# Values projected with features on the partitions and turned by a DMA, in an eight-core hybrid decoder layer

## The chip, the cores and the metric

One Trainium2 chip, eight cores; each core computes one of eight sequences by itself. The metric is the device time in microseconds of the slowest core. The kernel's time is the median of several executions; the profile is of one execution, on its slowest core.

## The reference, cut to what matters

```python
for l in range(DEPTH):                                  # DEPTH = 1
    xn = rms_norm(h, mix_norm[l])
    proj = jnp.einsum("bsd,dp->bsp", xn, w_in[l]) + b_in[l]
    q, k, v, cb, cc, cx, ga, gc = jnp.split(proj, splits, axis=-1)
    attn = sliding_window_attention(q, k, v, sinks[l])   # 8 heads, 2 kv heads of 64, window 128
    conv = cb * causal_depthwise_conv(cc * cx, conv_w[l])
    merged = (jax.nn.sigmoid(ga) * jnp.einsum("bsc,cd->bsd", attn, w_attn_branch[l])
              + jax.nn.sigmoid(gc) * jnp.einsum("bsc,cd->bsd", conv, w_conv_branch[l]))
    h = h + jnp.einsum("bsd,de->bse", merged, w_out[l])
    hn = rms_norm(h, ffn_norm[l])
    up = causal_depthwise_conv(jnp.einsum("bsd,df->bsf", hn, w_up[l]), ffn_conv_w[l])
    gate, val = jnp.split(up, 2, axis=-1)
    h = h + jnp.einsum("bsf,fd->bsd", jax.nn.silu(gate) * val, w_down[l])
return rms_norm(h, final_norm)
```

x is 8 x 4096 x 1024 in float32; v has 128 columns (2 kv heads of 64). The matmuls run in bf16 with float32 sums.

## The kernel before

A core takes its 4096 tokens as eight tiles t = 0 to 7 of T = 512 tokens (L = 7 is the last), each in four blocks s of 128. First the mixer runs over all eight tiles with its weights in SBUF, then the FFN over all eight. The engines have a program each, in a written order, tied by semaphores.

TensorE's order in a mixer tile: the projections q0 to q3 and k (`project`, L348: 8 matmuls that add up to features x 512 tokens in one PSUM bank), then v, then `scores(t, 0)` (L360, 4 matmuls), then for c = 0 to 3 the conv projections cx, cc, cb of that c, `scores(t, c + 1)` (c < 3), and `pv(t, c)` (L380, 8 matmuls: 4 with values, 4 for the sums of the weights). Then come the gates with the two branches (L457, L462), and the output projection (L389). The eight PSUM banks are handed out in exactly this order, round and round (`psum_order`): a group may start when what lay in its bank eight places earlier has been read (`bank_free`). So the bank of cc(t, 1) is that of cb(t, 0), which is free when VectorE has done `convT` of c = 0 (L728, semaphore convT_done).

v is projected in the other orientation: 32 matmuls of 128 x 128 (L439) with blocks of the normed input nT as weights, tokens on the partitions, as `pv` wants it. VectorE adds the bias and writes Vt (L700).

ScalarE in that stretch: evicts q0 to q3 (L559) and k (L564), then the four exponentials of `scores(t, 0)` (L540) with a table load ahead of the first, then cx(t, 0) (L573). VectorE: the normed rows of h of the tile before (`h_rows`, L666), the add for Vt, `mask(t, 0)` (L646, after the four exponentials), then for c = 0 cc * cx (L710), the convolution (L717, L722) and L728, then `mask(t, 1)` and the attention rows (L734).

SyncE's queue in tile t: four `store_h`, four `store_hn` of tile t - 1, four `load_x` of tile t + 1 (L928), and late in the tile four DMA transposes `turn_x` (L940), each of which turns 128 x 1024 bf16 into nT. GpSimd loads weights by its own DMA queue: the mixer's in tile 0, and from the start of tile L on the FFN's (L794, 512 KB each).

Of the kernel before, what the change touches and what calls it, by code (L numbers as in the profile page):

```python
# [8 lines left out]
BF16 = mybir.dt.bfloat16  # L9
# [4 lines left out]
T = 512  # L14
# [91 lines left out]
def build_nc(ntiles):  # L106
# [15 lines left out]
    with ExitStack() as ctx:  # L122
# [37 lines left out]
        QT = sb("QT", [128, 4, T], BF16)  # L160
        KT = sb("KT", [128, 128 + T], BF16)
        Vt = sb("Vt", [128, 5, 128], BF16)
        CX = [sb("CX%d" % i, [128, T + 2], F32) for i in range(2)]
        place_a = place[0]
        AC = sb("AC", [128, 8, T], BF16)
# [34 lines left out]
        sq_done = newsem("sq_done")  # L200
        x0a_done = newsem("x0a_done")
        qk_done = newsem("qk_done")
        exp_done = newsem("exp_done")
        ln_done = newsem("ln_done")
        rcp_done = newsem("rcp_done")
# [39 lines left out]
        wd_in = [newsem("wd_in%d" % i) for i in range(len(WD_LOADS))]  # L245
        x_in = [newsem("x_in%d" % i) for i in range(8)]
        h_out = [newsem("h_out%d" % i) for i in range(8)]
        nT_in = [newsem("nT_in%d" % i) for i in range(4)]
        hn_out = [newsem("hn_out%d" % i) for i in range(4)]
        hn_in = newsem("hn_in")  # L250
# [38 lines left out]
        def out_slot(t, s):  # L289
            return (4 * t + s) % 6, (4 * t + s) // 6  # L290

        def bank_free(pe, key):

            u = USE[key]
            if u < 8:
                return
            old = ORDER[u - 8]
            kind, t = old[0], old[1]
            if kind == "nx":
                pe.wait_ge(nT0_done, old[2] + 1)  # L300
            elif kind == "q":
                pe.wait_ge(qk_done, 5 * t + old[2] + 1)
            elif kind == "k":
                pe.wait_ge(qk_done, 5 * t + 5)
            elif kind == "v":
                pe.wait_ge(v_done, t + 1)
            elif kind == "sc":
                pe.wait_ge(exp_done, n_exp(t, old[2], old[3], old[4]))
            elif kind == "cx":
                pe.wait_ge(cx_done, 4 * t + old[2] + 1)  # L310
            elif kind == "cc":
                pe.wait_ge(ccx_done, 4 * t + old[2] + 1)
            elif kind == "cb":
                pe.wait_ge(convT_done, 4 * t + old[2] + 1)
            elif kind == "pv":
                pe.wait_ge(attn_done, 4 * t + old[2] + 1)
            elif kind == "dn":
                pe.wait_ge(ln_done, 4 * t + old[2] + 1)
            elif kind == "ga":
                pe.wait_ge(sig_done, 16 * t + 2 * old[2] + 1)  # L320
            elif kind == "gc":
                pe.wait_ge(sig_done, 16 * t + 2 * old[2] + 2)
            elif kind == "ab":
                pe.wait_ge(gm_done, 16 * t + 2 * old[2] + 1)
            elif kind == "vb":
                pe.wait_ge(gm_done, 16 * t + 2 * old[2] + 2)
            elif kind == "wo":
                pe.wait_ge(h_done, 8 * t + 2 * old[2] + old[3] + 1)
            elif kind == "dd":
                pe.wait_ge(dd_done, 8 * t + 2 * old[2] + old[3] + 1)  # L330
            elif kind == "up":
                j, half = divmod(old[2], 2)
                pe.wait_ge(ut_done, 88 * t + 4 * j + 2 + half + 1)


        def tensor_program(pe):
# [27 lines left out]
            def pv(t, qb):  # L364
                gq = 4 * t + qb
                pcs = [1] if gq == 0 else [0, 1]
                k = qb % 2
                pe.wait_ge(mk_done, gq + 1)
                pe.wait_ge(v_done, t + 1)
                if t > 0:  # L370
                    pe.wait_ge(kvh_done, 2 * t)
                for kind in ("pv", "dn"):
                    key = (kind, t, qb)
                    b = USE[key] % 8
                    bank_free(pe, key)
                    for kv in range(2):
                        for n_, pc in enumerate(pcs):
                            i = pc * 2 + kv
                            lhs = Vt[:, qb + pc, kv * 64:(kv + 1) * 64] if kind == "pv" else ones64[:, :]
                            ins = pe.matmul(ps[kv * 64:(kv + 1) * 64, b * 512:(b + 1) * 512], lhs,  # L380
                                            PT[k][:, i * 512:(i + 1) * 512], start=n_ == 0, stop=n_ == len(pcs) - 1)
                    ins.then_inc(full(key)[0], 1)
# [42 lines left out]
            for t in range(ntiles):  # L425
# [4 lines left out]
                        pe.wait_ge(nT_in[s], 16 * t)  # L430
                for it in range(5):
                    project(t, it)
                ap = weights(t, 5)
                key = ("v", t)
                b = USE[key] % 8
                bank_free(pe, key)
                for s in range(NSUB):
                    for kc in range(8):
                        ins = pe.matmul(ps[:, b * 512 + s * 128:b * 512 + (s + 1) * 128], nT[:, kc, s * 128:(s + 1) * 128],  # L439
                                        ap[:, kc * 128:(kc + 1) * 128], start=kc == 0, stop=kc == 7)  # L440
                ins.then_inc(full(key)[0], 1)
                scores(t, 0)
                for c in range(4):
                    for it in range(6 + 3 * c, 9 + 3 * c):
# [53 lines left out]
        def scalar_program(act):  # L498
# [54 lines left out]
            for t in range(ntiles):  # L553
# [8 lines left out]
                if t > 0:  # L562
                    act.wait_ge(kvh_done, 2 * t - 1)
                act.activation(out=KT[:, 128:128 + T], in_=bank(("k", t)), func=AF.Identity, bias=cc(C_BIAS + ITEMS[4][2]),  # L564
                               scale=1.0).then_inc(qk_done, 1)
                scores(t, 0)
                for c in range(4):
                    act.wait_ge(*full(("cx", t, c)))
# [67 lines left out]
        def vector_program(dve):  # L636
# [54 lines left out]
            for t in range(ntiles):  # L691
                if t == 1:
                    dve.wait_ge(g2_in, 16)
                if t > 0:
                    for s in range(NSUB):
                        h_rows(t - 1, s)
                dve.wait_ge(*full(("v", t)))
                if t > 0:
                    dve.wait_ge(kvh_done, 2 * t)
                dve.tensor_tensor(out=Vt[:, 1:5, :], in0=bank(("v", t)).rearrange("p (s n) -> p s n", s=4),  # L700
                                  in1=cc(C_BV, 128).unsqueeze(1).to_broadcast([128, 4, 128]), op=ALU.add).then_inc(v_done, 1)
                mask(t, 0)
                for c in range(4):
                    cx = CX[c % 2]
# [80 lines left out]
        def gpsimd_program(pool):  # L785
# [47 lines left out]
            for t in range(ntiles):  # L833
                if t == L:
                    for j in range(3):
                        load_up(j)
                for c in range(4):
                    cx = CX[c % 2]
                    n = 4 * t + c
                    if n >= 2:  # L840
                        pool.wait_ge(cvt_done, 3 * (n - 1))
                        pool.wait_ge(hs_done, n)
                    pool.tensor_copy(out=cx[:, 0:2], in_=cxh[:, c, :]).then_inc(hp_done, 1)
                    pool.wait_ge(ccx_done, n + 1)
                    pool.wait_ge(hp_done, n + 1)
                    pool.tensor_copy(out=cxh[:, c, :], in_=cx[:, T:T + 2]).then_inc(hs_done, 1)
                    if t == L:
                        for j in {0: (), 1: (3,), 2: (4, 5), 3: (6,)}[c]:
                            load_up(j)
                for c in range(8):  # L850
                    if t < L and 2 <= c <= 5:
                        root("x", t + 1, c - 2)
                    pool.wait_ge(gm_done, 16 * t + 2 * c + 2)
                    if t > 0 and c == 0:
                        pool.wait_ge(*full(("wo", t - 1, 3, 1)))
                    pool.tensor_tensor(out=mergedT[:, c, :], in0=tmp[2 * c % 6][:], in1=tmp[(2 * c + 1) % 6][:],  # L856
                                       op=ALU.add).then_inc(mg_done, 1)
                    if t < L and c == 0:
                        pool.wait_ge(*full(("dn", t, 3)))
                        pool.wait_ge(qk_done, 5 * t + 5)  # L860
                        pool.wait_ge(v_done, t + 1)
                        pool.tensor_copy(out=KT[:, 0:128], in_=KT[:, T:T + 128]).then_inc(kvh_done, 1)
                        pool.tensor_copy(out=Vt[:, 0, :], in_=Vt[:, 4, :]).then_inc(kvh_done, 1)
                    if t == L:
                        for j in {0: (7, 8, 9), 1: (10, 11), 2: (12,), 3: (13, 14)}.get(c, ()):
                            load_up(j)
                for s in range(NSUB):
                    root("h", t, s)
# [52 lines left out]
        def sync_program(sp):  # L921
# [14 lines left out]
            def turn_x(t, s):  # L936
# [2 lines left out]
                sp.wait_ge(*full(("gc", t - 1, 7)))  # L939
                sp.dma_start_transpose(out=nT[:, :, s * 128:(s + 1) * 128], in_=xsb[s][:]).then_inc(nT_in[s], 16)  # L940

            def store_hn(t, s):
                sp.wait_ge(*normed("h", t, s))
                r0 = t * T + s * 128
# [2 lines left out]
            def load_hn(t):  # L947
                if t > 0:
                    sp.wait_ge(*full(("up", t - 1, 43)))
                else:  # L950
                    sp.wait_ge(*full(("gc", L, 7)))
                    sp.wait_ge(*full(("v", L)))
                for s in range(NSUB):
                    sp.wait_ge(hn_out[s], 16 * (t + 1))
                sp.dma_start_transpose(out=hnT[:], in_=hn_d[t * T:(t + 1) * T, :]).then_inc(hn_in, 16)
# [24 lines left out]
            for t in range(ntiles):  # L980
                if t == 0:
                    sp.wait_ge(*full(("cb", 0, 2)))
                else:
                    for s in range(NSUB):
                        store_h(t - 1, s)
                    for s in range(NSUB):
                        store_hn(t - 1, s)
                if t < L:
                    for s in range(NSUB):
                        load_x(t + 1, s)  # L990
# [147 lines left out]
```

## Time and profile before

| | |
|---|---|
| time, median of 3 executions | 1699.89 us (1699.71 to 1700.5) |
| the profiled execution's own time | 1700.03 us |
| its span on the slowest core | 1698.4 us (all cores 1696.5 to 1698.4) |
| granted clock of TensorE | 0.995 to 0.996 on all cores |
| TensorE busy | 1676.0 us, 99% |
| VectorE / ScalarE / GpSimd busy | 949.0 / 735.2 / 531.9 us |

The span is the time from the first to the last instruction; the execution's own time is 1.6 us more. TensorE is busy nearly all of it, but a busy row of matmuls is not the same as matmuls at their closest spacing, so what counts below are the starts of matmuls.

### The profile page before, as it was taken

The page shows a single profiled execution, that of the slowest core. Times are in us where ns is not written, and L with a number is a line of the kernel's source. Part 1 is how long each engine was busy: PE and PEld are TensorE (multiplying, and loading weights), DVE is VectorE, ACT ScalarE, POOL GpSimd, SP SyncE. Part 2 cuts the span into 40 slices and gives each one's busy share as a digit, 9 for nine tenths or more (in the row PEclk, how much of TensorE's full clock was granted, in tenths as well). Part 3 has the DMA queues.
Part 4 walks back from the last instruction along what each step waited for, and adds up shares of the span by engine and source line. Part 5 has one row for each costly group of instructions (what it writes and reads, how often), then busy time and mean ns, then how long its engine had stood idle before and what let it go on. Part 6 is the DMA issues. An engine that isn't in the chain of part 4 may idle for free.

```text
span 1698.4 us, 28198 instructions; the slowest of 8 cores (1696.5 to 1698.4 us)
## 1 busy us (share of the span) xinstructions
PE 1676.0 (99%) x8058; PEld 755.4 (44%) x8058; DVE 949.0 (56%) x1290; ACT 735.2 (43%) x1535; POOL 531.9 (31%) x902
## 2 busy tenths in 40 slices
PE   8989999999999999999999999999999999999998
PEld 3434444444444444444444444444444444444443
DVE  2536364544545464637737648557477385574772
ACT  4525354444536353534515525335255253352451
POOL 4220413122231304234414414334144143342440
PEclk9999999999999999999999999999999999999999
DMA  8982130505031321578922120120221211201201
GB/s 154 203 150 84 38 113 1 150 1 149 1 110 40 71 79 38 125 124 208 165 74 63 23 78 26 38 87 1 59 66 13 70 43 38 88 1 50 75 1 50
DMA packets 102119, 125.30 MB, mean 74 GB/s; under 512 B 66000, under 2 KB 66256, under 8 KB 101968
## 3 DMA queue, kind: packets, MB, share of 16 engines
q1 hardware_dynamic: 86352, 93.08, 19.2%
q0 software_dynamic: 15616, 30.41, 11.6%
q8 instruction: 70, 1.15, 0.3%
q14 instruction: 81, 0.66, 0.1%
HBM read 96.21 MB, written 41.94 MB: 81 GB/s over the span
## 4 chain that ended last, share of the span: by engine, by line
PE 97%; DMA 1%; another core or an unknown queue 0%; POOL 0%; issue 0%; SPq 0%; DVE 0%; ACT 0%; POOLq 0%; ACTq 0%; DVEq 0%
PE ps L485 36%; PE ps L348 27%; PE ps L402 18%; PE ps L389 7%; PE ps L457 3%; PE ps L462 3%; PE ps L380 2%; PE ps L360 1%; DMA s_W<-wst 1%; PE ps L439 1%; DMA s_X<-x 1%; POOL s_W L789 0%; SPq L928 0%; DVE s_X L781 0%
## 5 line engine op out<-in xcount | busy, mean ns | idle before, releaser
L485 PE MATMUL ps<-s_hnT,s_W 128*128 128x512 bf16 x2816 | 609.1, 379 | 0.0
L766 DVE SCALAR_TENSOR_TENSOR s_tmp<-ps,s_cst,s_tmp 128x511 f32<-128x511 f32 x704 | 478.2, 741 | 117.5 <-POOL s_tmp L902 102.2
L348 PE MATMUL ps<-s_nT,s_W 128*128 128x512 bf16 x2112 | 473.2, 379 | 2.2 <-DMA s_W<-wst 2.2
L485 PEld LDWEIGHTS ps<-s_hnT,s_W 128*128 128x128 bf16 x2816 | 275.4, 98 | 332.4
L619 ACT ACTIVATE s_tmp<-ps,s_cst 128x512 f32<-128x512 f32 x352 | 241.1, 687 | 223.6 <-PE ps L485 215.5
L348 PEld LDWEIGHTS ps<-s_nT,s_W 128*128 128x128 bf16 x2112 | 203.0, 98 | 258.3 <-issue 21.1
L894 POOL TENSOR_TENSOR s_actT<-s_tmp,s_tmp 128x512 bf16<-128x512 f32 x176 | 224.3, 1275 | 126.6 <-ACT s_tmp L606 126.3
L742 DVE TENSOR_TENSOR s_tmp<-ps,s_tmp 128x512 f32<-128x512 f32 x128 | 87.6, 690 | 197.5 <-PE ps L457 169.3
L856 POOL TENSOR_TENSOR s_mergedT<-s_tmp,s_tmp 128x512 bf16<-128x512 f32 x64 | 106.4, 1662 | 218.2 <-DVE s_tmp L742 218.2
L597 ACT ACTIVATE s_tmp<-ps,s_cst 128x512 f32<-128x512 f32 x128 | 87.1, 687 | 176.2 <-PE ps L348 176.1
L504 ACT ACTIVATE s_tmp<-s_X 128x1024 bf16<-128x1024 f32 x32 | 33.8, 1057 | 252.5 <-DVE s_X L775 252.5
L807 POOL TENSOR_SCALAR s_va<-s_ss 128x1 f32<-128x1 f32 x96 | 22.7, 236 | 364.3 <-ACT s_tmp L504 256.6
L775 DVE TENSOR_TENSOR s_X<-ps,s_X 128x512 f32<-128x512 f32 x64 | 43.9, 691 | 144.1 <-PE ps L402 143.0
L606 ACT ACTIVATE s_tmp<-s_tmp 128x512 f32<-128x512 f32 x176 | 110.6, 628 | 28.6 <-DVE s_tmp L766 28.6
L902 POOL TENSOR_TENSOR s_tmp<-s_tmp,s_fx 128x2 f32<-128x2 f32 x308 | 59.6, 195 | 193.0 <-ACT s_tmp L619 191.4
L389 PE MATMUL ps<-s_W,s_mergedT 128*128 128x512 bf16 x512 | 114.3, 385 | 5.7 <-DMA s_W<-wres 5.7
L504 ACT ACTIVATE s_PT<-s_X 128x1024 bf16<-128x1024 f32 x60 | 63.1, 1052 | 108.1 <-DVE s_X L676 108.1
L402 PE MATMUL ps<-s_W,s_actT 128*128 128x512 bf16 x384 | 93.3, 379 | 0.0
L540 ACT ACTIVATE s_PT<-ps 128x512 bf16<-128x512 f32 x126 | 65.1, 602 | 58.0 <-PE ps L360 57.9
L781 DVE SCALAR_TENSOR_TENSOR s_X<-s_X,s_rs,s_G 128x1024 f32<-128x1024 f32 x32 | 41.1, 1284 | 87.3 <-POOL s_rs L815 87.3
L676 DVE TENSOR_TENSOR s_X<-ps,s_X 128x512 f32<-128x512 f32 x64 | 43.5, 690 | 73.8 <-PE ps L389 73.8
L389 PEld LDWEIGHTS ps<-s_W,s_mergedT 128*128 128x128 bf16 x512 | 50.6, 99 | 68.3 <-issue 9.6
(81 smaller groups left out, 1313.6 us busy)
## 6 DMA issues: line engine op xcount, KB each, us to landing
s_X<-x SPq DMA_DIRECT2D x32, 512.0 KB, 8.3
h<-s_X SPq DMA_DIRECT2D x32, 512.0 KB, 2.7
s_X<-h SPq DMA_DIRECT2D x32, 512.0 KB, 8.8
out<-s_X SPq DMA_DIRECT2D x32, 512.0 KB, 2.6
s_W<-wst POOLq DMA_DIRECT2D x24, 512.0 KB, 12.4
s_W<-wst POOLq DMA_DIRECT2D x12, 768.0 KB, 40.0
hn<-s_xsb SPq DMA_DIRECT2D x32, 256.0 KB, 2.4
s_W<-wres POOLq DMA_DIRECT2D x2, 1024.0 KB, 78.1
```

Of the source, the lines that this page charges most:

```text
L348: ins = pe.matmul(bank(key), ap[:, kc * 128:(kc + 1) * 128], nT[:, kc, :], start=kc == 0, stop=kc == 7)
L389: ins = pe.matmul(bank(key), mergedT[:, kc, s * 128:(s + 1) * 128], W[:, NI_MIX + kc, hh * 512:(hh + 1) * 512], start=kc == 0, stop=kc == 7)
L402: ins = pe.matmul(bank(key), actT[:, j, s * 128:(s + 1) * 128], ap[:, hh * 512:(hh + 1) * 512], start=j == 0, stop=j == 21)
L485: ins = pe.matmul(bank(key), W[:, m, kc * 128:(kc + 1) * 128], hnT[:, kc, :], start=kc == 0, stop=kc == 7)
L504: act.activation(out=junk, in_=src, func=AF.Square, scale=1.0 / 32.0, accum_out=ss[:, col:col + 1]).then_inc(sq_done, 1)
L597: act.activation(out=tmp[(2 * c + i) % 6][:], in_=bank(key), func=AF.Sigmoid, bias=cc(C_BIAS + ITEMS[18 + 3 * c + i][2]), scale=1.0).then_ ...
L606: act.activation(out=tmp[2 * j % 6][:], in_=tmp[2 * j % 6][:], func=AF.Silu).then_inc(silu_done, 1)
L619: act.activation(out=tmp[m % 6][:], in_=bank(key), func=AF.Identity, scale=cc(C_FW + m * 3 + 2)).then_inc(fa_done, 1)
L742: dve.tensor_tensor(out=x[:], in0=bank((kind, t, c)), in1=x[:], op=ALU.mult).then_inc(gm_done, 1)
L766: dve.scalar_tensor_tensor(out=a[:, lo:T], in0=bank(("up", t, m))[:, 0:T - lo], scalar=cc(C_FW + m * 3 + kk), in1=a[:, lo:T], op0=ALU.mult ...
L856: pool.tensor_tensor(out=mergedT[:, c, :], in0=tmp[2 * c % 6][:], in1=tmp[(2 * c + 1) % 6][:], op=ALU.add).then_inc(mg_done, 1)
L894: pool.tensor_tensor(out=actT[:, j, :], in0=tmp[2 * j % 6][:], in1=tmp[(2 * j + 1) % 6][:], op=ALU.mult).then_inc(act_done, 1)
```

## The change

From tile 1 on, v is projected like k: 8 matmuls of 128 x 512 with the weights stationary, features on the partitions. ScalarE evicts it with its bias into a new tile VT (128 x 512, bf16) right after k's eviction and ahead of the exponentials of `scores(t, 0)`. SyncE then issues one DMA transpose VT to Vt, which stands in its queue ahead of the four `load_x`. `pv`, GpSimd's copy of the last block and `load_hn(0)` wait for that DMA in place of VectorE's add, which is left in tile 0 alone. Tile 0 stays as it was.

```diff
+        VT = sb("VT", [128, T], BF16)
...
+        def v_there(t):
+            return (v_done, 1) if t == 0 else (v_in, 16 * t)
...
             elif kind == "v":
-                pe.wait_ge(v_done, t + 1)
+                pe.wait_ge(v_done if t == 0 else vT_done, max(t, 1))
...
-                pe.wait_ge(v_done, t + 1)
+                pe.wait_ge(*v_there(t))
...
+                if t > 0:
+                    project(t, 5)
+                else:
...
...
+                if t > 0:
+                    act.wait_ge(*full(("v", t)))
+                    if t > 1:
+                        act.wait_ge(v_in, 16 * (t - 1))
+                    act.activation(out=VT[:], in_=bank(("v", t)), func=AF.Identity, bias=cc(C_BIAS + ITEMS[5][2]),
+                                   scale=1.0).then_inc(vT_done, 1)
                 scores(t, 0)
...
-                dve.wait_ge(*full(("v", t)))
-                if t > 0:
-                    dve.wait_ge(kvh_done, 2 * t)
-                dve.tensor_tensor(out=Vt[:, 1:5, :], in0=bank(("v", t)).rearrange("p (s n) -> p s n", s=4),
-                                  in1=cc(C_BV, 128).unsqueeze(1).to_broadcast([128, 4, 128]), op=ALU.add).then_inc(v_done, 1)
+                if t == 0:
+                    dve.wait_ge(*full(("v", 0)))
+                    dve.tensor_tensor(out=Vt[:, 1:5, :], in0=bank(("v", 0)).rearrange("p (s n) -> p s n", s=4),
+                                      in1=cc(C_BV, 128).unsqueeze(1).to_broadcast([128, 4, 128]), op=ALU.add).then_inc(v_done, 1)
                 mask(t, 0)
...
-                        pool.wait_ge(v_done, t + 1)
+                        pool.wait_ge(*v_there(t))
...
+            def turn_v(t):
+                sp.wait_ge(vT_done, t)
+                sp.wait_ge(kvh_done, 2 * t)
+                sp.dma_start_transpose(out=Vt[:, 1:5, :], in_=VT[:]).then_inc(v_in, 16)
...
-                    sp.wait_ge(*full(("v", L)))
+                    sp.wait_ge(v_in, 16 * L)
...
+                if t > 0:
+                    turn_v(t)
                 if t < L:
                     for s in range(NSUB):
                         load_x(t + 1, s)
```

## Rows read from the trace of the kernel before

**Rows 1.** The page, chain that ended last: shares of the span by engine.
```profile
PE 97%; DMA 1%; another core or an unknown queue 0%; POOL 0%; issue 0%; SPq 0%; DVE 0%; ACT 0%; POOLq 0%; ACTq 0%; DVEq 0%
```

**Rows 2.** Timeline, 118 to 140 us (tile 1): start, duration, engine, line, count, idle before.
```profile
125.04 8.80 PE L348 MATMUL ps<-s_nT,s_W 128*128 128x512 bf16 x40
...
132.22 2.49 SPq L928 DMA_DIRECT2D s_X<-x  x4
...
133.67 1.95 PE L439 MATMUL ps<-s_W,s_nT 128*128 128x128 bf16 x32
133.99 0.69 ACT L564 ACTIVATE s_KT<-ps,s_cst 128x512 bf16<-128x512 f32 x1 [1.04 <-PE ps L348]
...
135.56 0.90 PE L360 MATMUL ps<-s_QT,s_KT 64*128 64x512 bf16 x4
135.80 0.69 DVE L700 TENSOR_TENSOR s_Vt<-ps,s_cst 128x512 bf16<-128x512 f32 x1 [4.14 <-PE ps L439]
...
136.08 1.28 ACT L540 ACT_TABLE_LOAD   x1 [1.40 <-PE ps L360]
...
136.39 3.84 PE L348 MATMUL ps<-s_nT,s_W 128*128 128x512 bf16 x17
137.37 2.06 ACT L540 ACTIVATE s_PT<-ps 128x512 bf16<-128x512 f32 x4
...
139.54 1.22 DVE L646 TENSOR_TENSOR s_PT<-s_PT,s_cbf 128x2048 bf16<-128x2048 bf16 x1 [3.05 <-ACT s_PT L540]
```

**Rows 3.** Timeline, 140 to 160 us (tile 1 from `scores(1, 1)` on).
```profile
140.68 0.74 DVE L710 SCALAR_TENSOR_TENSOR s_CX<-ps,s_cst,s_tmp 128x512 f32<-128x512 f32 x1
...
141.67 0.60 PE L360 MATMUL ps<-s_QT,s_KT 64*128 64x512 bf16 x4
...
142.21 0.62 PE L380 MATMUL ps<-s_PT,s_Vt 128*64 128x512 bf16 x4
...
143.19 1.41 PEld L348 LDWEIGHTS ps<-s_nT,s_W 128*128 128x128 bf16 x8 [0.41 <-issue]
143.20 5.35 PE L348 MATMUL ps<-s_nT,s_W 128*128 128x512 bf16 x24
143.97 0.75 DVE L728 SCALAR_TENSOR_TENSOR s_AC<-ps,s_cst,s_tmp 128x512 bf16<-128x512 f32 x1 [0.17 <-DVE s_tmp L722]
...
144.84 3.21 PEld L348 LDWEIGHTS ps<-s_nT,s_W 128*128 128x128 bf16 x16 [0.24 <-issue]
...
150.00 4.86 PEld L348 LDWEIGHTS ps<-s_nT,s_W 128*128 128x128 bf16 x24 [0.41 <-issue]
```

**Rows 4.** Timelines, 234 to 239 us (tile 2) and 700 to 705 us (tile 7).
```profile
237.29 0.75 DVE L728 SCALAR_TENSOR_TENSOR s_AC<-ps,s_cst,s_tmp 128x512 bf16<-128x512 f32 x1 [0.17 <-DVE s_tmp L722]
...
238.16 0.83 PEld L348 LDWEIGHTS ps<-s_nT,s_W 128*128 128x128 bf16 x5 [0.25 <-issue]
...
703.86 0.75 DVE L728 SCALAR_TENSOR_TENSOR s_AC<-ps,s_cst,s_tmp 128x512 bf16<-128x512 f32 x1 [0.17 <-DVE s_tmp L722]
...
704.72 0.19 PEld L348 LDWEIGHTS ps<-s_nT,s_W 128*128 128x128 bf16 x2 [0.24 <-issue]
```

**Rows 5.** Timeline of ScalarE, 770 to 810 us: a table load behind an activation.
```profile
786.05 0.16 ACT L624 ACTIVATE s_uh<-ps 128x2 f32<-128x2 f32 x1
786.23 1.28 ACT L606 ACT_TABLE_LOAD   x1
```

**Rows 6.** Line L940, all 28 transposes; then DMA issues, 95 to 135 us, median to landing.
```profile
L940 SPq DMA_TRANSPOSE s_nT<-s_xsb x28: 1218/1251/4625, 101.3 to 673.8; - x28
DMA to landing us min/median/max: 3.1/3.3/8.0
...
s_nT<-s_xsb SPq DMA_TRANSPOSE x4, 5.3
```

**Rows 7.** Stages: each engine's busy time, TensorE's granted clock, DMA share, GB/s.
```profile
696.00:700.00 4.00, 4.00 (x20) 1.76 (x20) 0.95 (x2) 3.88 (x6) 0.91 (x2) 1.00 1.13 223
```

**Rows 8.** Timeline, 168 to 182 us: the first square of tile 2's rows.
```profile
172.59 1.05 ACT L504 ACTIVATE s_PT<-s_X 128x1024 bf16<-128x1024 f32 x1
```

More of the change, by code:

```diff
@@ L202, in build_nc @@
         qk_done = newsem("qk_done")
+        vT_done = newsem("vT_done")
         exp_done = newsem("exp_done")
@@ L247, in build_nc @@
         h_out = [newsem("h_out%d" % i) for i in range(8)]
+        v_in = newsem("v_in")
         nT_in = [newsem("nT_in%d" % i) for i in range(4)]
@@ L432, in tensor_program @@
                     project(t, it)
[L433 to L441, printed above, removed]
+                if t > 0:
+                    project(t, 5)
+                else:
+                    ap = weights(t, 5)
+                    key = ("v", t)
+                    b = USE[key] % 8
+                    bank_free(pe, key)
+                    for s in range(NSUB):
+                        for kc in range(8):
+                            ins = pe.matmul(ps[:, b * 512 + s * 128:b * 512 + (s + 1) * 128], nT[:, kc, s * 128:(s + 1) * 128],
+                                            ap[:, kc * 128:(kc + 1) * 128], start=kc == 0, stop=kc == 7)
+                    ins.then_inc(full(key)[0], 1)
                 scores(t, 0)
```

## The prediction, made before the changed kernel was run

> **What bounds the kernel now.** I read the chain that ended last first: TensorE is 97% of it [rows 1], so a microsecond counts only if it moves matmul starts. The change touches one place in each mixer tile, so the second view is the timeline there, of tile 1 [rows 2, 3]; the other tiles repeat it. Three things are to be seen.
>
> First, the pace: 40 projection matmuls take 8.80 us with a last one of 0.38, so they start 0.216 us apart [rows 2].
>
> Second, a side chain runs from TensorE over ScalarE and VectorE back to it. The first scores are full at about 136.0; the table load starts at 136.08, the exponentials at 137.37, the mask at 139.54, cc * cx at 140.68, and the last step, L728, ends at 143.97 + 0.75 = 144.72 [rows 2, 3]. None of these links has slack: ScalarE had idled 1.40 us for the scores, VectorE 3.05 us for the exponentials, and L710 and L728 follow the step before at once.
>
> Third, where that chain meets TensorE again: cc(1, 1) needs the bank that L728 frees. Its weight load starts at 144.84, 0.12 us behind L728's end, and after an idle 0.24 us in weight loads that otherwise run through (24 in one row at 150.00) [rows 3]. Measured from the weight load that opens cx(1), it starts 1.65 us later in tile 1 [rows 3]. In tiles 2 and 7, too, it stands 0.12 and 0.11 us behind L728's end [rows 4]. So this load is timed by VectorE, not by TensorE. Its matmul still starts in step (24 matmuls from 143.20 in 5.35 us are a pace of 0.216; the ninth is at 144.93) [rows 3]. The slack is therefore zero: the chain costs nothing today, and every tenth that it comes later costs a tenth.
>
> **The change, part by part.**
>
> *TensorE, gain.* Before, from the first value matmul (133.67) to cx(1, 0) (136.39): 2.72 us, namely 1.89 for the 32 small matmuls and 0.83 for four scores [rows 2]. After: the eighth wide matmul starts 7 x 0.216 = 1.51 after the first; the step from such a row to scores is 141.67 less 136.39 less 23 x 0.216, so 0.31; and scores behind wide matmuls take 142.21 - 141.67 = 0.54, not 0.83 [rows 2, 3]. Sum 2.36, a gain of 0.36 us a tile, 2.5 us over seven tiles if it is kept. If the scores keep their 0.83, the gain is 0.07 a tile.
>
> A rule bears on the size. The Trainium skill (TensorE: Matmul & The Clock Gate, Back-to-back issue gap) gives a sustained spacing of about 81 ns for 128 columns and 131 ns for 512. By it the values would go from 2.6 to 1.0 us. The rows show 59 ns (1.89 us / 32) and 216 ns, and the sum goes by these.
>
> *ScalarE, loss.* The eviction of VT costs what k's does, 0.69 us [rows 2]. ScalarE is idle from 134.68 to 136.08, which looks like cover, but V is full too late for it. K's last matmul starts 0.21 before 133.67, at 133.46, and its eviction at 133.99, so 0.53 later [rows 2]. The last value matmul starts at 133.67 + 1.51 = 135.18; its eviction runs from 135.71 to 136.40. Behind it the table load, which starts 0.02 us behind an activation's end where it doesn't wait [rows 5]: 136.42 in place of 136.08. The chain starts 0.34 us late. Bounds: back-to-back exponentials overlap by 0.11 each (four of 0.60 in 2.06), which would make it 0.23 [rows 2]; half an eviction more than I count would make it 0.42.
>
> *Where it lands.* L728 then ends at 145.06, the weight load is at 145.18, cc(1, 1) at 145.27. TensorE, 0.36 ahead, would want it at 144.57: it stands still for 0.70 us and is 0.34 us later than before. All the gain is lost here and 0.34 is added. Behind this point everything (L710 of c = 1 too) is timed by TensorE again, and no later bank is near its limit, as the weight loads of c = 1 run through [rows 3]. Sum: 7 x 0.34 = +2.4 us; by the bounds 7 x 0.23 = +1.6 to 7 x 0.42 = +2.9. So short a stop is priced at full clock.
>
> *VectorE.* Seven adds of 0.69 us go [rows 2]. They ended at 136.49 and the mask starts at 139.54 after idle, so they are worth nothing.
>
> *SyncE and the transpose.* VT is there at 136.40. The transposes of before, each of 128 x 1024, land 3.1 to 3.3 us after issue on a quiet queue [rows 6]; this one has half the bytes. I take 3.3, below it 1.6 (half). It lands at 139.8; `pv` wants it at 142.21 - 0.36 = 141.85. Slack 2.0 us, and the stop of 0.70 at cc(1, 1) behind it swallows as much again: only a landing more than 6.1 us after issue costs anything beyond the sum.
>
> A rule speaks against this step. The Trainium skill (VectorE: DVE Perf Modes, The three transpose paths) gives 1309 ns for a 128 x 128 block by DMA. Four blocks one after the other would be 5.2 us, landing at 141.6: just in time still. The row of 3.3 us for eight blocks shows that they don't go one after the other [rows 6].
>
> Queued behind the new wait on SyncE are four loads of x, now issued from 137 on and not 132.2; their first reader is at 172.59 [rows 2, 8], so over 30 us cover them. GpSimd's copy and `load_hn(0)` wait on something long landed. The wait of ScalarE for v_in is on the tile before.
>
> In tile 7 GpSimd's weight loads are in flight at that moment: all DMA engines are busy from 696 to 700 us [rows 7]. Tile 0's transposes, issued under weight loads, took 5.3 us in the median and 8.0 at most [rows 6]. By 5.3 nothing is added; by 8.0, with V at 696.3 and the limit 6.1, tile 7 adds 1.9 us, once. I take 0.
>
> **The sum.** The profiled span of 1698.4 becomes 1700.8; with 1.6 around it 1702.4, against its own 1700.03. The median of before is 0.14 lower, so I predict 1702.3 us, +0.14%.
>
> **Rivals.**
> 1. *The gain is kept* (1697.4 us, -2.5). It needs the step at 144.84 to have about 0.7 us of slack. For it: no matmul waits there before. Against: that load follows L728 by 0.11 to 0.12 in three tiles [rows 3, 4]. A part of it, ScalarE's delay smaller than counted, ends between 1698 and 1701.
> 2. *Tile 7's transpose is late*: the sum and up to 1.9 us, 1703.3 to 1704.2. For it: the full DMA engines [rows 7]. Against: half the bytes, and a median of 5.3.
> 3. *The transpose is late in every tile*, as when each takes the 8.0 us of the worst row. `pv` starts at 144.5 in place of 142.21, and TensorE goes on from there without a second stop: +2.3 a tile, +16, about 1716. It decides from 6.1 us on. Against: 3.3 us on a quiet queue [rows 6].
> 4. *The change moves nothing*: ScalarE's delay is hidden and the scores keep 0.83: 1699.4. It falls with rival 1.
>
> **Numbers.** Forecast 0.68 (own range 1701.2 to 1703.2); rivals 1 and 4, with what lies between, 0.13; rival 2 0.13; rival 3 0.06. The range 1698.6 to 1704.8 leaves out rival 3, and the full gain of rival 1. A measurement of this kernel tells a change from none at about 0.2%, 3.4 us: faster means under 1696.5, slower over 1703.3. Faster 0.03 (beyond rival 1's full gain), slower 0.21 (rivals 2 and 3, and the upper edge of the forecast), same 0.76.
>
> **What the profile after would show.** Right: 8 wide matmuls in place of 32 small ones, at 0.216, scores at 0.54 behind them; ScalarE's VT eviction and table load without idle between; the mask about 0.34 us later counted from the first value matmul; a stop of TensorE of about 0.7 us ahead of cc(t, 1), released by L728, in seven tiles, and 11.6 us from the first value matmul to cc(t, 1) where it is 11.26 now. Transposes of V landing in 3.3 us or less. Wrong: no stop there (rival 1), or `pv` waiting for a DMA (rivals 2 and 3).

## The result, and the profile after

| | before | after |
|---|---|---|
| time, median of 6 executions | 1699.8 us | 1707.53 us (1706.8 to 1708.64) |
| ratio | | 1.0045, 95% interval 1.0035 to 1.0056 |
| span of the profiled execution | 1698.4 us | 1707.1 us |

In some executions of most kernels here the cores of one die, or of both, are granted a lower clock and take some per cent longer; the medians and ratios here and below leave those executions out.

The change makes the kernel 7.7 us slower; 2.4 were forecast, with a range up to 1704.8. The prediction was wrong. The page of the kernel after: TensorE's share of the chain [rows 1] has gone from 97% to 95%, DMA's from 1% to 2%.

```profile
span 1707.1 us, 27882 instructions; the slowest of 8 cores (1703.6 to 1707.1 us)
...
PE 95%; DMA 2%; issue 1%; DVE 1%; ACT 0%; another core or an unknown queue 0%; POOL 0%; SPq 0%; POOLq 0%; ACTq 0%; DVEq 0%
```

Where the microseconds went is read from the start of the output projection (64 matmuls, one piece of the chain) in each tile: start, duration, what. First the kernel before, then the kernel after.

```profile
108.70 16.50 PE ps L389 x64
204.71 13.81 PE ps L389 x64
...
577.98 13.81 PE ps L389 x64
671.27 13.81 PE ps L389 x64
764.59 13.81 PE ps L389 x64
```

```profile
108.75 16.07 PE ps L395 x64
204.55 13.81 PE ps L395 x64
...
578.93 13.81 PE ps L395 x64
672.87 13.81 PE ps L395 x64
773.18 13.81 PE ps L395 x64
```

The output projection is called wout from here on, and a tile's length is the time from one wout start to the next. Tiles 2 to 5 take 93.32 us before and 93.6 after (373.27 and 374.38 for the four, +1.1). Tile 6 takes 93.29 and 93.94 (+0.65). Tile 7 takes 93.32 and 100.31: +7.0. Tile 1, with the cold start in it, gives 0.2 back. The sum is 8.5 of the 8.7 us between the spans. So there are two losses: a small one in each tile, about as forecast, and a large one in tile 7 alone.

In the timelines PE is TensorE's matmuls, PEld its weight loads, ACT ScalarE, DVE VectorE, POOL GpSimd and SPq SyncE's queue. The bracket at the end of a line is the idle time before it and what ended it.

**The small loss**, tile 1 of the kernel after (timeline, 132 to 150 us), against [rows 2, 3]:

```profile
135.11 1.01 PE L366 MATMUL ps<-s_QT,s_KT 64*128 64x512 bf16 x4
135.28 0.69 ACT L579 ACTIVATE s_VT<-ps,s_cst 128x512 bf16<-128x512 f32 x1 [0.98 <-PE ps L354]
...
135.98 1.28 ACT L549 ACT_TABLE_LOAD   x1
...
136.05 5.35 PE L354 MATMUL ps<-s_nT,s_W 128*128 128x512 bf16 x24
136.10 1.20 SPq L959 DMA_TRANSPOSE s_Vt<-s_VT  x1
...
141.87 0.63 PE L386 MATMUL ps<-s_PT,s_Vt 128*64 128x512 bf16 x4
...
143.88 0.75 DVE L742 SCALAR_TENSOR_TENSOR s_AC<-ps,s_cst,s_tmp 128x512 bf16<-128x512 f32 x1 [0.17 <-DVE s_tmp L736]
...
144.75 3.15 PEld L354 LDWEIGHTS ps<-s_nT,s_W 128*128 128x128 bf16 x16 [0.48 <-issue]
```

The table load stands right behind VT's eviction, and the weight load of cc(1, 1) again 0.12 us behind the end of the step that frees its bank (143.88 + 0.75 = 144.63). It now comes 1.89 us behind the load that opens cx(1), at 142.86, where it came 1.65 us behind: TensorE stands still. The first value matmul is at 135.11 - 0.31 - 7 x 0.216 = 133.29. From it to cx(1, 0), at 136.05, are 2.76 us, where [rows 2] gave 2.72 before: TensorE gained nothing, as the four scores take 0.94 us and not the 0.54 that I counted.

**The large loss**, tile 7 of the kernel after (timeline, 686 to 722 us), with the transposes' line and two stages (columns as in [rows 7]):

```profile
694.14 0.72 POOL L808 DMA_DIRECT2D s_W<-wst  x1 [1.78 <-PE ps L354]
...
697.19 0.69 ACT L579 ACTIVATE s_VT<-ps,s_cst 128x512 bf16<-128x512 f32 x1 [1.04 <-PE ps L354]
...
697.59 0.71 POOL L808 DMA_DIRECT2D s_W<-wst  x1 [2.73 <-PE ps L354]
...
698.02 1.27 SPq L959 DMA_TRANSPOSE s_Vt<-s_VT  x1
...
703.26 0.61 PE L366 MATMUL ps<-s_QT,s_KT 64*128 64x512 bf16 x4
...
705.80 0.75 DVE L742 SCALAR_TENSOR_TENSOR s_AC<-ps,s_cst,s_tmp 128x512 bf16<-128x512 f32 x1 [0.17 <-DVE s_tmp L736]
...
707.80 1.06 PE L386 MATMUL ps<-s_PT,s_Vt 128*64 128x512 bf16 x4 [3.94 <-DMA s_Vt<-s_VT]
...
709.66 7.37 PE L354 MATMUL ps<-s_nT,s_W 128*128 128x512 bf16 x24
```

```profile
DMA to landing us min/median/max: 2.4/2.4/9.4
```

```profile
704.00:708.00 4.00, 0.20 (x2) 0.21 (x4) 3.39 (x4) 1.86 (x4) 0.00 (x0) 0.87 0.61 108
708.00:712.00 4.00, 4.00 (x14) 1.30 (x11) 0.21 (x1) 1.77 (x5) 0.00 (x0) 0.50 0.00 0
```

Six of the seven transposes land in about 2.4 us, the one of tile 7 in 9.4. The first `pv` would follow `scores(7, 1)` by 0.54 us, at 703.80; it waits for the transpose and starts 4.0 us later (3.94 of them idle). Behind the stop the granted clock is 0.50 (the 1.2 GHz level of 2.4), with no DMA traffic in that stage: `pv` to cx(1) takes 1.86 us and not 0.99, and the 24 projections 7.37 and not 5.35. These are 2.9 us more. With 0.1 ahead of cx(7, 0) (25.11 us from wout of tile 6 to it, 25.00 before), 4.0 + 2.9 make the 7.0. The 0.3 of the other tiles isn't in it: L742 has freed the bank of cc(7, 1) at 706.55, while TensorE still stands. This is the slowest core; over the eight cores the slow matmuls cost 1.4 to 2.9 us.

### The profile page after: what moved, and what is told of

It is laid out like the page before. It is cut to its first block, busy times and chain, and to the rows that moved or that the text cites. A ratio compares the mean times of both kernels' runs of the same rounds, so it can differ in the third digit from the quotient of the medians.

```text
span 1707.1 us, 27882 instructions; the slowest of 8 cores (1703.6 to 1707.1 us)
## 1 busy us (share of the span) xinstructions
PE 1679.1 (98%) x7890; PEld 748.1 (44%) x7890; DVE 943.9 (55%) x1283; ACT 739.8 (43%) x1542; POOL 531.8 (31%) x902
## 4 chain that ended last, share of the span: by engine, by line
PE 95%; DMA 2%; issue 1%; DVE 1%; ACT 0%; another core or an unknown queue 0%; POOL 0%; SPq 0%; POOLq 0%; ACTq 0%; DVEq 0%
PE ps L494 36%; PE ps L354 26%; PE ps L408 18%; PE ps L395 7%; PE ps L471 3%; PE ps L466 3%; PE ps L386 2%; DMA s_W<-wst 1%; PE ps L366 1%; DMA s_Vt<-s_VT 1%; DMA s_X<-x 1%; ACT s_PT L549 0%; DVE s_tmp L736 0%; POOL s_W L803 0%
## 5 line engine op out<-in xcount | busy, mean ns | idle before, releaser
L354 PE MATMUL ps<-s_nT,s_W 128*128 128x512 bf16 x2168 | 488.6, 380 | 3.0 <-DMA s_W<-wst 2.0
L354 PEld LDWEIGHTS ps<-s_nT,s_W 128*128 128x128 bf16 x2168 | 208.7, 98 | 268.8 <-issue 26.3
L408 PE MATMUL ps<-s_W,s_actT 128*128 128x512 bf16 x384 | 93.3, 379 | 0.0
```

Of the source, the lines that this page charges most:

```text
L354: ins = pe.matmul(bank(key), ap[:, kc * 128:(kc + 1) * 128], nT[:, kc, :], start=kc == 0, stop=kc == 7)
L408: ins = pe.matmul(bank(key), actT[:, j, s * 128:(s + 1) * 128], ap[:, hh * 512:(hh + 1) * 512], start=j == 0, stop=j == 21)
```

## The experiments

Tile lengths are in us, from wout to wout; the range in tile 7 is over the cores whose chain shows it. "Above before" compares medians with the kernel before on the same chip.

| kernel | tiles 2 to 5 | tile 6 | tile 7 | time as a ratio to before |
|---|---|---|---|---|
| before | 93.3 (tile 2 up to 93.45) | 93.29 | 93.3 | |
| after | 93.60 | 93.95 | 98.3 to 100.3 | 1.0045 (1.0035 to 1.0056) |
| a1_tile7_old | 93.60 | 93.95 | 93.3 | 1.0012 (1.0001 to 1.0024) |
| a2_hold_loads | 93.60 | 93.95 | 93.6 to 93.9 | 1.0013 (1.0002 to 1.0023) |
| a3_fill | 93.60 | 93.95 | 97.3 to 97.9 | 1.0035 (1.002 to 1.005) |
| a4_dve_evict | 93.32 (one 93.56) | 93.3 (once 93.72) | 96.4 to 99.8 | 1.0042 (1.0026 to 1.0058) |
| a5_hold_third | 93.60 | 93.95 | 94.5 to 95.5 | 1.0027 (1.0014 to 1.004) |
| b3_extra_evict | 93.60 (one 93.97) | 93.60 | 93.60 | 0.9999 (0.9959 to 1.0039) |
| b1_waits_once | 93.25 to 93.37 | 93.25 | 93.25 | no interval |
| b4_early_table | 93.03 | 93.03 | 93.03 | 0.9989 (0.9978 to 1.0) |
| c1_all | 92.97 | 92.97 | 93.4 | 0.9987 (0.9976 to 0.9998) |
| c3_six_tiles | 92.97 | 92.97 | 93.03 | 0.9988 (0.9979 to 0.9997) |
| d1_early_table | 93.03 | 93.03 | 93.03 | 0.9989 (0.9979 to 0.9999) |

On the chip of a5, b3, b1 and b4, cores 0 to 3 were granted 0.985 with either kernel and set the time, so those four are read from the tile lengths.

**Is it tile 7?** (a1_tile7_old)

```diff
-                if t > 0:
+                if 0 < t < L:
                     project(t, 5)
```

(and the same condition at the eviction, the add and the transpose)

> The change made in tiles 1 to 6 only; tile 7 projects, evicts and places its values as before. Theory (the loss is mainly one event in tile 7: its transpose lands 9.4 us after issue, TensorE stops for 3.9 us and then runs slowly for some us, 7.0 us in all by the starts of the output projection): 1700.7 to 1701.5, some 1 to 1.6 us above before, left from tiles 2 to 6. Rival (the loss is spread over the seven tiles, about 1.1 each): 1706.4.

Tile 7 is back at 93.3 and the other tiles are unchanged; the time is 2.2 us above before. That is 0.1%, and 0.6 us more than expected (tiles 2 to 6 account for 1.8), but about 5.5 of the 7.7 us are gone with one tile. The loss is not spread.

**What makes the transpose late?** (a2_hold_loads, a5_hold_third)

```diff
                 if t == L:
+                    pool.wait_ge(v_in, 16 * L)
                     for j in range(3):
                         load_up(j)
```

> The changed kernel, and in tile 7 GpSimd issues its first three weight loads (512 KB each) only after the values' transpose has landed. Theory (those loads make the transpose late): it lands in 2.4 us as in the other tiles, no stop before the first pv of tile 7, time 1700.9 to 1701.8. Rival 1 (it is late in tile 7 for another reason, such as the stores ahead of it on SyncE's queue): landing stays near 9 us, time 1707.5. Rival 2 (the loads held back are now late for the FFN): the stop moves to the FFN's start, 2 us or more of it.

The DMA issues of a2 on core 3 from 690 to 712 us, size and median to landing:

```profile
s_Vt<-s_VT SPq DMA_TRANSPOSE x1, 2.8
```

It lands in 2.4 to 3.0 us on all cores, and `pv` doesn't wait. The stores that stand ahead of it on SyncE's queue are unchanged, so rival 1 is out. Time 2.0 us above before. What is left over the 93.60 of the other tiles, up to 0.3 us, is a stop at cc(7, 1) (0.22 to 0.39 us on the four cores that show it); GpSimd's small copy, which the convolution waits for, stands behind the held loads. No stop moved to the FFN.

```diff
-                    for j in range(3):
+                    for j in range(2):
                         load_up(j)
+                    pool.wait_ge(v_in, 16 * L)
+                    load_up(2)
```

> The changed kernel, and in tile 7 only the third of GpSimd's first weight loads, which is issued 0.4 us ahead of the transpose, waits until the values have landed; the first two go out as before, 2.5 and 5 us earlier. Theory A (everything of GpSimd's that is still moving delays the transpose): it lands between the 2.8 of all three held and the 8.6 to 9.8 of none held, about 5 us; pv of tile 7 then waits 0 to 1 us, time 1701.5 to 1703. Theory B (the third load alone does it): landing 2.4 to 3 us. Theory C (the two earlier ones do it): landing 8 us or more, time 1707.

Core 4 of a5, all seven transposes, then its timeline in tile 7:

```profile
DMA to landing us min/median/max: 2.4/2.7/6.2
```

```profile
705.65 1.61 DVE L736 SCALAR_TENSOR_TENSOR s_tmp<-s_CX,s_cst,s_tmp 128x512 f32<-128x512 f32 x2 [2.02 <-POOL s_CX L859]
...
708.32 3.61 PE L354 MATMUL ps<-s_nT,s_W 128*128 128x512 bf16 x16 [1.18 <-DVE s_AC L742]
```

With two loads in flight the latest transpose of a core takes 5.1 to 6.2 us, with three 8.6 to 9.8 in the kernel after (8.3 on one core of a4), with none 3.0 at most. That is theory A, a dose and its answer. By what means the loads hold the transpose up, these runs don't separate. `pv` stands idle for 0.7 us at most. Tile 7's further 1 us is the stop at cc(7, 1) (1.18): VectorE waits 2.02 us for GpSimd's copy, which stands behind the held load. With it the time is 5.0 us above before, where up to 3.2 were expected.

The Trainium skill (Trainium Kernel Development and Optimization, Key Constraints) says that DMAs from SyncE's, ScalarE's and GpSimd's queues run on the same 16 DMA engines and interleave. The landings of 2.4, 6 and 9.4 us agree.

**Is the slow stretch behind the stop the clock?** (a3_fill)

```diff
+                if t == L and qb == 0:
+                    bank_free(pe, ("pv", t, qb))
+                    b = USE[("pv", t, qb)] % 8
+                    for _ in range(18):
+                        pe.matmul(ps[0:64, b * 512:(b + 1) * 512], ones64[:, :], PT[k][:, 0:512], start=True, stop=True)
                 pe.wait_ge(*v_there(t))
```

> The changed kernel, and in tile 7 TensorE does 18 extra matmuls of 512 columns (3.9 us) into the bank of the first pv, ahead of its wait for the values; they are overwritten. Theory (of the 7.0 us of tile 7 some 2.9 are matmuls at half clock after the stop: 0.9 in the pv and 2.0 in the 24 projections behind it): granted clock stays 1.00, the 24 projections take 5.3 us again and not 7.3, time 1704.4 to 1705.0. Rival (they are slow because the DMA traffic disturbs them): they stay at 7.3, time 1707.5.

Its stage and timeline in tile 7, core 4:

```profile
708.00:712.00 4.00, 3.84 (x23) 1.96 (x23) 0.86 (x2) 1.95 (x6) 0.00 (x0) 1.00 0.00 0
```

```profile
704.91 3.86 PE L379 MATMUL ps<-s_PT,s_ones 128*64 128x512 bf16 x17
...
710.00 5.13 PE L354 MATMUL ps<-s_nT,s_W 128*128 128x512 bf16 x23 [0.16 <-issue]
```

The clock stays at 1.00 and the projections are at 5.3 us again, with the same late transpose. Theory holds. The time is 6.0 us above before and not 4.6 to 5.2. Tile 7 is 0.7 to 3.0 us shorter, by core. Part of the missing time is the filling itself: the 18 matmuls take 3.9 us on every core, and in the kernel after `pv` stood idle for only 3.1 to 3.7 us on six of the eight, so no tile 7 is under 97.3. The Trainium skill (TensorE: Matmul & The Clock Gate, Why this matters for your kernels) warns that a long gap between bursts of matmuls puts the array back to its lower clock; the 0.50 behind the stop of 3.9 us, and the 1.00 with the gap filled, agree.

**What is the 0.3 us of every tile?** (a4_dve_evict, b3_extra_evict)

```diff
-                    act.activation(out=VT[:], in_=bank(("v", t)), func=AF.Identity, ...
...
+                    dve.tensor_scalar(out=VT[:], in0=bank(("v", t)), scalar1=1.0, scalar2=cc(C_BIAS + ITEMS[5][2]),
+                                      op0=ALU.mult, op1=ALU.add).then_inc(vT_done, 1)
```

> The changed kernel with the eviction of the value bank into VT done by VectorE (0.7 us, while it is idle) in place of ScalarE. Theory (the 0.29 us that every undisturbed tile loses come from ScalarE's eviction ahead of the exponentials, over the chain that frees the bank of cc(t, 1)): the table load starts as soon as the first scores are full, the tile from wout to wout is 93.2 to 93.3 us and not 93.59, time 1705.2 to 1706.0. Rival (the loss per tile is TensorE's own, from the wide matmuls): 93.6 us a tile, time 1707.5.

Tile 1 of a4:

```profile
136.78 1.28 ACT L549 ACT_TABLE_LOAD   x1 [1.34 <-PE ps L366]
...
144.00 2.92 PEld L354 LDWEIGHTS ps<-s_nT,s_W 128*128 128x128 bf16 x15 [0.41 <-issue]
```

The table load waits for the scores again and not for an eviction, and the weight loads run through cc(1, 1), the ninth of them, without a stop. The tiles are at 93.32 again. By its time alone (6.8 us above before) the run would be missed: tile 7's event hides the gain, and one tile of 93.56 takes a part back.

b3 goes the other way and adds only the eviction to the kernel before:

```diff
+                if t > 0:
+                    act.wait_ge(*full(("v", t)))
+                    act.activation(out=VT[:], in_=bank(("v", t)), func=AF.Identity, bias=cc(C_BIAS + ITEMS[5][2]),
+                                   scale=1.0).then_inc(vT_done, 1)
                 scores(t, 0)
```

> The kernel before with one thing added in tiles 1 to 7: ScalarE copies the full value bank with bias into an unused tile ahead of the exponentials of scores(t, 0) (0.69 us), VectorE's add waits for it. Theory (the chain from ScalarE over VectorE to the bank of cc(t, 1) has no slack before): the table load starts 0.42 us later, TensorE stops about 0.4 us ahead of cc(t, 1), a tile takes 93.7 us and not 93.3, time 1702.5 to 1703.2. Rival (there is slack; the 0.29 us of the change come from elsewhere): 93.3 us a tile, time 1700.

Tile 2 of b3, core 5:

```profile
226.35 0.69 ACT L572 ACTIVATE s_VT<-ps,s_cst 128x512 bf16<-128x512 f32 x1 [1.04 <-PE ps L443]
...
227.06 1.28 ACT L544 ACT_TABLE_LOAD   x1
...
234.96 0.75 DVE L737 SCALAR_TENSOR_TENSOR s_AC<-ps,s_cst,s_tmp 128x512 bf16<-128x512 f32 x1 [0.17 <-DVE s_tmp L731]
...
235.82 3.15 PEld L352 LDWEIGHTS ps<-s_nT,s_W 128*128 128x128 bf16 x16 [0.46 <-issue]
```

93.60 us a tile: the change's whole small loss with small value matmuls and no transpose. The load of cc is 0.11 us behind L737's end. The chain had no slack. The loss is 0.30 where I expected 0.4, since ScalarE starts the eviction earlier than I took from VectorE's add. Its time decides nothing: the interval, 0.9959 to 1.0039, holds both the expected 2.7 to 3.4 us and none.

**Why did TensorE gain nothing?** (b1_waits_once, b4_early_table)

```diff
             def scores(t, qb):
+                if qb == 0:
+                    pe.wait_ge(qk_done, 5 * t + 5)
+                    if t > 0:
+                        pe.wait_ge(kvh_done, 2 * t - 1)
...
-                        pe.wait_ge(qk_done, 5 * t + 5)
-                        if t > 0:
-                            pe.wait_ge(kvh_done, 2 * t - 1)
```

> The kernel before with TensorE's two waits ahead of every score matmul (for q and k, and for GpSimd's copy) made once per tile, as they hold for the whole tile. Theory (after the wait for k's eviction TensorE is fed too slowly to start the four scores of c = 0 in pairs; with fewer waits it is not, but the bank of cc(t, 1) comes no earlier): scores(t, 0) to cx(t, 0) take 0.55 to 0.65 us and not 0.83, and TensorE stops as much longer ahead of cc(t, 1); 93.3 us a tile, time within 0.5 us of before. Rival (the gain stays): 93.0 us a tile, time 1697.5.

Tile 2 of b1, core 5:

```profile
227.30 0.61 PE L361 MATMUL ps<-s_QT,s_KT 64*128 64x512 bf16 x4
...
227.84 5.35 PE L348 MATMUL ps<-s_nT,s_W 128*128 128x512 bf16 x24
...
236.59 3.15 PEld L348 LDWEIGHTS ps<-s_nT,s_W 128*128 128x128 bf16 x16 [0.54 <-issue]
```

The scores take 0.54 us (0.83 in [rows 2]), with the small value matmuls still ahead of them. So it was the repeated waits, not the form of the value matmuls, that slowed them. The gain is lost at cc(t, 1), all but 0.07: 93.25 us in place of 93.32.

```diff
+                act.activation(out=xq[:], in_=mhalf[:, 0:1], func=AF.Exp)
                 scores(t, 0)
```

> As b1_waits_once, and ScalarE does an exponential of one column right behind k's eviction, so that the table load of 1.28 us falls into its idle time ahead of the first scores. Theory (zero slack in that chain): exponentials, mask and the bank of cc(t, 1) come 1.3 us earlier, no stop there, and now the gain at the scores stays: 93.0 to 93.1 us a tile, time 1697.5 to 1698.3. Rival (scores(t, 0) are slow for another reason than the waits): 93.3 us a tile, time as before.

Tile 2 of b4, core 5:

```profile
226.41 1.28 ACT L568 ACT_TABLE_LOAD   x1
...
234.61 4.86 PEld L349 LDWEIGHTS ps<-s_nT,s_W 128*128 128x128 bf16 x24 [0.41 <-issue]
```

The 24 weight loads of c = 0 now run through, as those of c = 1 did in [rows 3], and a tile takes 93.03: the 0.28 of the scores stays. Fewer waits and the early table load together are a gain of 0.29 us a tile, fewer waits alone one of 0.07. The early table load alone was not run.

**The best version, and what the wide form is worth** (c1_all, c3_six_tiles, d1_early_table; edits as above)

> The changed kernel with all four cures: VectorE evicts VT, the two waits of the scores once per tile, the exponential table loaded behind k's eviction, and GpSimd's first weight loads of tile 7 behind the values' landing. Theory: nothing waits at cc(t, 1), and the 0.07 us that eight wide matmuls save over 32 small ones now stay on top of the 0.27 of the scores: 92.9 to 93.0 us a tile in tiles 2 to 6, transpose in 2.4 to 3 us in tile 7, time 2 to 2.6 us under before. Rival (with the wide form the scores are fed no faster than before): 93.2 to 93.3 us a tile, 0.5 us under before at best.

> As c1_all, but tile 7 projects and places its values as before, so that no load of GpSimd's is held. Theory: 92.9 to 93.0 us in tiles 2 to 6, 93.0 in tile 7, 2.2 to 2.8 us under before; if holding the loads costs something in tile 7 (GpSimd's small copies stand behind them), this one is 0.2 to 1 us faster than c1_all.

> The kernel before with the waits of the scores once per tile and the early table load (b4_early_table again, beside the two others on one chip). Theory: 93.03 us a tile, 1.9 to 2.2 us under before, and 0.4 to 0.6 us over c3_six_tiles, which is all that the wide projection is worth here. Rival (the wide projection is worth nothing or costs): c3_six_tiles no faster than this.

Starts of wout in tiles 1 and 6, c3 on core 3, then d1 on core 6:

```profile
207.06 13.81 PE ps L402 x64
...
671.89 13.81 PE ps L402 x64
```

```profile
206.94 13.81 PE ps L391 x64
...
672.10 13.81 PE ps L391 x64
```

c3 is 1.9 us under before (median 1700.05 against 1701.96), c1 2.1, d1 1.7. All three are faster by about 0.1%, each interval ending just under 1. The wide projection is worth 0.06 us a tile: 464.83 us for five tiles against 465.16, so 92.97 against 93.03. The spacing of the matmuls gave 0.07 (1.89 against 1.51 + 0.31). In time, c3 and d1 cannot be told apart: 0.2 us, where 0.4 to 0.6 was expected. Holding the loads costs tile 7 0.4 us (93.4 against 93.03), but in time c3, which holds none, isn't the 0.2 to 1 us faster than c1 that was expected. The gains of c3 and d1 are 0.3 and 0.2 us under their ranges.

## Why the prediction was wrong, point by point

- **What bounds the kernel; zero slack at cc(t, 1)**: right. b3 shows it from one side, b1 and b4 from the other.
- **ScalarE's delay and where it lands, +0.34 a tile**: right in mechanism; measured 0.28 to 0.30 in undisturbed tiles (a4 takes it away, b3 makes it alone). The stop at cc(t, 1) was forecast at 0.70 us and is about 0.2, since the next term was wrong. The upper bound had a slip: half an eviction more is 0.34 + 0.35 = 0.69 us, not 0.42.
- **TensorE's gain, 0.36 a tile**: wrong, and without effect here. I took the scores' 0.54 us from scores behind wide matmuls and put the difference down to the small matmuls. It is the waits (b1). Of the two ends I gave, 0.07 was the true one (c3 against d1: 0.06).
- **VectorE's adds worth nothing; x loads covered**: nothing in the trace after waits for them.
- **The transpose in tiles 1 to 6**: 3.3 us taken, 2.4 to 2.7 measured (once 3.5); no wait, as forecast.
- **The transpose in tile 7**: the step that failed. I took 5.3 us, with 8.0 as the end, from tile 0's transposes and priced the worst at 1.9 us. It landed in 9.4, beyond the worst row. Tile 0's rows had other loads around them; the nearer evidence was in [rows 7], all DMA engines busy at that very moment, and I took no cost from it.
- **"So short a stop is priced at full clock"**: right for stops of 0.2 to 1.2 us, and silent on 3.9 us. The fall of the clock adds 2.9 us on the slowest core (a3 takes it away) and was in no term and no rival.

A nearer landing could have been read, too (DMA issues of the kernel before, core 5: 217 to 239 us in tile 2, then 691 to 692 us in tile 7):

```profile
hn<-s_xsb SPq DMA_DIRECT2D x4, 256.0 KB, 2.2
```

```profile
hn<-s_xsb SPq DMA_DIRECT2D x1, 256.0 KB, 8.7
```

The last of SyncE's stores in tile 7, issued beside the weight loads, took 8.7 us where tile 2's took 2.2.

Rival 2 had the place and the cause; its price was 1.9 us and the true one 6.7 over the other tiles' 93.60. By the prediction's own limit of 6.1 us a landing in 9.4 costs 3.3. The clock adds 2.9, and 0.5 is the way to and from the DMA, counted as nothing: it is issued 0.14 us behind VT's end (697.88) and `pv` starts 0.4 us behind the landing.

## What to carry to other kernels

Price a new DMA where it will be issued: list what other queues have in flight at that time in every tile, also in the one whose loads differ from the rest, as the queue's quiet landing says nothing of it. To a stop of TensorE of some microseconds, add the time at the lower clock behind it. And before counting a gain on the busiest engine, look for the side chain that meets it next: a weight load that keeps a constant distance from another engine's end, tile after tile, has no slack.

## What the runs showed that I had not expected

- A transpose of 128 KB on SyncE's queue lands in 2.4 us alone, in 5.1 to 6.2 us beside two weight loads of GpSimd's (512 KB each) and in 8.3 to 9.8 us beside three.
- Two waits that have long been met, repeated ahead of each of four matmuls, cost 0.28 us a tile (0.83 against 0.54) where TensorE has just waited for another engine. The same waits ahead of `scores(t, 1)` cost nothing visible: 0.54 us in [rows 3]. How the sequencer spends that time is argued only.
- One tile of some kernels is 0.24 to 0.4 us longer on many cores at once (tile 6 after and in a1, a2, a3 and a5, tile 4 in a4 and b3). In tile 6 of the kernel after, VectorE idles 0.53 us ahead of L742 with its input ready, where other tiles have 0.17. It hits another tile in another program; its cause stays open.
